# Sampled attention of a hybrid decoder step: summed pages requested two sequences ahead, page numbers loaded four at once

### Which function is being tuned?

```python
past_c = pool_cmp[layer, page_table].reshape(DB, nbp, BLOCK, 2, N_KV, HEAD_DIM)
summ = einsum('bnlcgd,cld->bncgd', past_c, w_cmp)            # weighted sums over blocks of 64 rows
p_c = masked_softmax(q . summ_keys)                          # attention to the 32 block sums
top = top_k(sum of p_c over the heads of a group)            # ranks the blocks: 15 best and the current one
o_s = softmax(q . keys of the chosen blocks) @ their values  # selected pages (pool_sel[page_table])
o_w = softmax(q . keys of the last 512 tokens) @ their values
o = g0 * o_c + g1 * o_s + g2 * o_w
```

### Which lines change?

SP's program for the stage is written anew; no other engine's is touched. The four page numbers of a slot are read together, ahead of its four DMAs. The summed pages run two sequences ahead: before the loop, those of sequence 1 are requested after `summed` of sequence 0; in turn b, SP waits for `summed` of b + 1 and then requests the summed pages of b + 2, c0 and c1 first, and c2 and c3 between the selected pages. The last two turns have no such pages, so the loop has six turns and the seventh is written out. The amount of data and the number of DMAs stay as they are.

```diff
 def load(name, cache, b):
+    first = b * NPG + 4 * int(name[1])
+    numbers = table[0:1, ds(first, 4)].bitcast(I32)
+    _, four = nc.values_load_multi_w_load_instructions(numbers, engines=[mybir.EngineType.SP], min_val=0, max_val=cache.shape[0] - 1)
     for j in range(4):
-        page = sp.value_load(table[0:1, ds(b * NPG + (4 * int(name[1]) + j), 1)].bitcast(I32), min_val=0, max_val=cache.shape[0] - 1)
-        sp.dma_start(slot[name][:, j:j + 1, :], cache[ds(page, 1), :, :]...).then_inc(landed[name], 16)
+        sp.dma_start(slot[name][:, j:j + 1, :], cache[ds(four[j], 1), :, :]...).then_inc(landed[name], 16)
...
-for q in Q:
-    load(f"c{q}", cmp_, 0)
+def summed_pages(qs, b):
+    for q in qs:
+        load(f"c{q}", cmp_, b)
+
+def selected_pages(q, b):
+    sp.wait_ge(PE.sem, PE.at(f"pv{q}", b))
+    settled(sp)
+    load(f"s{q}", sel_, b + 1)
+
+def turn(b, last_two):
+    if not last_two:
+        sp.wait_ge(summed, b * 1 + 2)
+        settled(sp)
+        summed_pages((0, 1), b + 2)
+    selected_pages(0, b)
+    selected_pages(1, b)
+    if not last_two:
+        summed_pages((2,), b + 2)
+    selected_pages(2, b)
+    if not last_two:
+        summed_pages((3,), b + 2)
+    selected_pages(3, b)
+    sp.wait_ge(PE.sem, PE.at("pvw", b))
+    settled(sp)
+    load_rest(b + 1)
+
+summed_pages(Q, 0)
 for q in Q:
     load(f"s{q}", sel_, 0)
 load_rest(0)
-with sp.Fori(0, LAST) as b:
-    sp.wait_ge(summed, b * 1 + 1)
-    settled(sp)
-    for q in Q:
-        load(f"c{q}", cmp_, b + 1)
-    for q in Q:
-        sp.wait_ge(PE.sem, PE.at(f"pv{q}", b))
-        settled(sp)
-        load(f"s{q}", sel_, b + 1)
-    sp.wait_ge(PE.sem, PE.at("pvw", b))
-    settled(sp)
-    load_rest(b + 1)
+sp.wait_ge(summed, 1)
+settled(sp)
+summed_pages(Q, 1)
+with sp.Fori(0, LAST - 1) as b:
+    turn(b, False)
+turn(LAST - 1, True)
```

More of the change, by code:

```diff
@@ L979, in load @@
                 def load(name, cache, b):
+                    first = b * NPG + 4 * int(name[1])
+                    numbers = table[0:1, ds(first, 4)].bitcast(I32)
+                    _, four = nc.values_load_multi_w_load_instructions(numbers, engines=[mybir.EngineType.SP], min_val=0, max_val=cache.shape[0] - 1)
                     for j in range(4):
-                        page = sp.value_load(table[0:1, ds(b * NPG + (4 * int(name[1]) + j), 1)].bitcast(I32), min_val=0, max_val=cache.shape[0] - 1)
-                        sp.dma_start(slot[name][:, j:j + 1, :], cache[ds(page, 1), :, :].rearrange("n t c -> t n c")).then_inc(landed[name], 16)
+                        sp.dma_start(slot[name][:, j:j + 1, :], cache[ds(four[j], 1), :, :].rearrange("n t c -> t n c")).then_inc(landed[name], 16)
                 def load_rest(b):
```

### Where does the old version spend its time?

One profiled execution on the slowest core, in us unless ns is written; L12 is line 12 of the kernel. 1 busy time (PEld: TensorE's weight loads), 2 busy tenths in 40 slices (PEclk: granted clock), 3 DMA queues, 4 the chain that ended last, 5 costly groups with the idle time before them and its releaser, 6 DMA issues. The chain is left out here.

```text
span 3198.0 us, 53896 instructions
## 1 busy us (share of the span) xinstructions
PE 2823.7 (88%) x19131; PEld 2363.0 (74%) x19131; DVE 1417.2 (44%) x2621; ACT 956.9 (30%) x1898; POOL 510.2 (16%) x616
## 2 busy tenths in 40 slices
PE   6898866565679889999999979898999989999999
PEld 4896653232379767677777757576999989999998
DVE  4542433233335345565555421004666643566642
ACT  3223322222233333332333211002444332344332
POOL 0000013424200033433433300000000000000000
PEclk9995557666689989999999989998999999999999
DMA  5730026565655212222222245532444444444453
GB/s 176 233 106 10 0 60 196 156 192 160 184 173 149 72 47 62 62 59 61 57 56 55 59 155 156 135 118 76 150 146 152 140 139 147 136 153 145 127 161 111
DMA packets 369287, 378.22 MB, mean 118 GB/s; under 512 B 37114, under 2 KB 329037, under 8 KB 367897
## 3 DMA queue, kind: packets, MB, share of 16 engines
q1 hardware_dynamic: 363444, 359.25, 38.2%
q0 software_dynamic: 1296, 13.11, 1.1%
q10 hardware_dynamic: 4438, 4.40, 0.5%
HBM read 357.00 MB, written 27.94 MB: 120 GB/s over the span
## 5 line engine op out<-in xcount | busy, mean ns | idle before, releaser
L229 DVE TENSOR_TENSOR ffn_lo<-ffn_raw,ffn_hi 128x1024 fp32r<-128x1024 f32 x264 | 319.6, 1223 | 365.7 <-ACT ffn_hi L225 365.5
L340 PE MATMUL bank<-n_hi,ffn_hi 128*128 128x320 f32 x1408 | 438.0, 311 | 14.9 <-DVE ffn_lo L229 14.9
L225 ACT CAST ffn_hi<-ffn_raw 128x1024 fp32r<-128x1024 f32 x264 | 275.6, 1048 | 557.3 <-PE bank L340 524.8
L340 PE MATMUL bank<-n_lo_ffn,ffn_hi 128*128 128x320 f32 x1408 | 436.8, 310 | 0.0
L340 PE MATMUL bank<-n_hi,ffn_lo 128*128 128x320 f32 x1408 | 436.6, 310 | 0.0
L340 PEld LDWEIGHTS bank<-n_hi,ffn_hi 128*128 128x128 f32 x1408 | 265.8, 189 | 16.2 <-issue 16.0
L340 PEld LDWEIGHTS bank<-n_lo_ffn,ffn_hi 128*128 128x128 f32 x1408 | 265.9, 189 | 0.0
L340 PEld LDWEIGHTS bank<-n_hi,ffn_lo 128*128 128x128 f32 x1408 | 265.8, 189 | 0.0
L340 PE MATMUL bank<-g_hi,ffn_hi 128*128 128x320 f32 x704 | 219.9, 312 | 13.5 <-DVE ffn_lo L229 13.5
L2010 POOL TENSOR_TENSOR gate_low<-work,gate_high 128x512 fp32r<-128x512 f32 x128 | 166.5, 1301 | 368.6 <-ACT gate_high L1892 368.5
L340 PE MATMUL bank<-g_lo,ffn_hi 128*128 128x320 f32 x704 | 218.9, 311 | 0.0
(11 more groups left out here) (393 smaller groups left out, 5772.2 us busy)
## 6 DMA issues: line engine op xcount, KB each, us to landing
ffn_raw<-w_up SPq DMA_DIRECT2D x176, 512.0 KB, 3.7
ffn_raw<-w_down SPq DMA_DIRECT2D x88, 512.0 KB, 3.6
ring_attention<-cache_kv_sel SPq DMA_DIRECT2D x128, 256.0 KB, 2.9
work<-w_in SPq DMA_DIRECT2D x128, 256.0 KB, 2.8
work<-cache_kv_cmp SPq DMA_DIRECT2D x96, 256.0 KB, 2.9
shift_raw<-w_in SPq DMA_DIRECT2D x48, 512.0 KB, 3.7
qkv_raw<-w_in SPq DMA_DIRECT2D x40, 512.0 KB, 4.3
ring_out<-w_out SPq DMA_DIRECT2D x16, 1024.0 KB, 5.4
```

The source lines that it names most:

```text
L225: self.nc.scalar.copy(self.hi[:, j % 4, :, 0:n], self.raw[:, j % 4, :, 0:n]).then_inc(self.rounded, 1)
L229: self.nc.vector.tensor_tensor(self.lo[:, j % 4, :, 0:n], self.raw[:, j % 4, :, 0:n], self.hi[:, j % 4, :, 0:n].bitcast(F32), ALU.subtract ...
L340: ins = nc.tensor.matmul(out, lhs, rhs, start=first and n == 0, stop=last and n == 2)
```

### How fast was the old version?

| | us |
|---|---|
| runs | 3208.2, 3206.62, 3202.91; median 3206.62 |
| profiled execution | 3200.9 |
| its span | 3198.0, granted clock 0.895 |
| PE busy | 2823.7 (88%) |
| DVE busy | 1417.2 (44%) |
| ACT busy | 956.9 (30%) |
| POOL busy | 510.2 (16%) |

### What happened to the run time?

The edit saved 1.8% of the run time.

| | median us | runs | ratio to before |
|---|---|---|---|
| before, same chip | 3204.76 | 3199.31 to 3208.2 (4) | |
| changed kernel | 3148.84 | 3141.98 to 3150.66 (4) | 0.9823 (95%: 0.9802 to 0.9844) |

The forecast was 3143 us, 63 less than the median then known; measured are 3148.84, 56 us less than before on the same chip. The span of the profiled execution fell from 3198.0 to 3140.1, by 57.9 us, and all of it lies in the sampled attention: its last matmul ends at 840.49 instead of 898.28.

The account below looks back on a forecast made before the run. A serial lap SP, POOL, PE, SP was taken to bound each 54.25 us turn. A 45.2 us turn saves 54.3 over six turns, plus 7 and 1.5 in first and last pass: 63 us, giving 3143; 8-in-10 range 3103 to 3182.

Parts of the forecast that it names:

- The lap before: Loop over sequences: SP requests, POOL multiplies, PE sums and releases SP, all serial, 54.3 us a turn.
- SP's group: SP's four page requests with their numbers: 3.3 us taken, between 2.7 (one stall shared by four) and 4.55 (nothing shared).
- that rival: Reading four numbers at once saves nothing on SP: groups of 4.55 us, turn 52.4, 13 us less, 3194; chance 12%.
- X: In each turn, the end of the block sums of sequence b+1, from which summed pages of b+2 are requested.
- k0: PE's transposition of the keys of the first selected slot: could begin at X + 9.9, loses about 2.9 us waiting.
- ranking: DVE's ranking, beginning 9.2 us after k0, at X + 22.0; four two-operand operations of 1.23 us.
- s3: The fourth selected slot of four pages, requested by SP: forecast to land at X + 29.2.
- k3: PE's transposition of the keys of s3, standing ahead of the score: forecast to have its pages only at X + 29.2.
- score: PE's score that needs the ranking: X + 31.0 by the pages, X + 33.3 with the collision.
- The collision: POOL's multiplications delay DVE's two-operand ranking operations: 3.6 us taken, 0 to 6, putting the score 2.3 later than s3 allows.
- The sum: Whole kernel: six turns 54.3 us less, first pass 7, last pass 1.5, together 63 us.
- The slower rival: SP becomes the bound: costs from 1.55 us a page; at 1.8, turn 62.1, kernel 47 longer, 3254; chance 4%.

Follow-up runs that it names:

- run with the numbers only: Kernel before, with only the page-number load replaced: four numbers read at once, the old order of requests kept; 3170.85 us, ratio 0.9889.
- the run gave 3202: Changed kernel with the new order of requests but the old load, one page number at a time; 3202.42 us, ratio 0.9995.
- the run without the multiplication: Changed kernel with POOL's multiplication of the summed pages by w_cmp left out, POOL only passing the signal on; 3131.99 us, ratio 0.9776.
- the mix tried last: Changed kernel with requests s0, s1, c0, s2, c1, s3, window, c2, c3: 3156.22 us with the range check, 3104.34 us without it.

### Why was the prediction right, step by step?

- **The lap before** was read rightly. The run with the numbers only kept it and shortened it by what SP saved in it.
- **SP's group**: 3.3 us taken, 3.5 as the estimate of load records in a row, 3.5 to 3.7 measured. The reason given was wrong: the load is one record for four numbers (0.30 us), as the 2.7 us estimate had it, but the range checks are not shared. So the 0.62 us of one number were no single stall: some 0.25 of them were the check, and the agreement that the prediction noted there was one of the sum only. That SP saves on the numbers at all was named a condition of the gain. It is the condition: with 4.8 us a group nothing was left, and I had priced that rival at 3194 where the run gave 3202.
- **The places in the turn**, in us after X, predicted and measured in the turn shown: k0 12.8 and 14.9; ranking 22.0 and 23.3; s3 landed 29.2, k3 33.6; score 33.3 and 35.3; end of the key phase 40.0 and 41.3; block sums 5.2 and 3.6; turn 45.2 and 44.9 (mean 45.8). The pages came later than reckoned, by 0.3 us a group and by a landing of 3.6 us (median) instead of 2.9. What follows the score gave 2.3 us back, 0.7 in the key phase and 1.6 in the sums. Those took less than my lower bound of 4.2: they ran at the high clock, and the records of groups that follow each other overlap (1.06 us long, 0.88 from start to start at 790.67), so durations must not be added up.
- **The collision**: 3.6 us taken, 3.8 measured (10.5 us from the start of the ranking's copy to the end of the bias, 6.7 before). Its size was right and its role was not: I had it last by 2.3 us, and the run without the multiplication shows that s3 and k3 were last, with 0.4 us between. That the turn still came out within 0.6 us of the forecast is partly luck: I had the path through the pages 4.3 us too early (31.0 for 35.3), the collision, wrongly on the path, covered 2.3 of it, and the shorter rest of the turn the other 2.0. The trace agrees with the lock that the Trainium skill names ("SBUF — State Buffer", section on the two separate sides): an instruction of DVE waited 0.94 us, less than one POOL instruction (1.23). The bias operation, which has one tensor operand, was held up too, 1.09 for 0.18 us.
- **The sum**: six turns 54.3 predicted and 51.1 measured, first pass 7 and 5.9 (the first sums inside the loop end at 519.7, before at 503.90 + 19.7 + 1.9 = 525.5), last pass 1.5 and 0.8 (46.2 us instead of 47.0): 63 and 57.8.
- **The slower rival** had the wrong point from which it decides. By my reckoning SP had to cost 1.55 us a page; the runs put the break-even at 1.2 us a page (4.8 a group), almost the price of the kernel before. The slack on which the low chance of 4% rested was not there; the lower price of the numbers kept the change clear of that point.

### What carries over to other kernels?

When several engines form a lap, a request moved out of it gains only until the next serial stretch, here one queue's issue work between a release and the last item that is needed; count that stretch in items times price, and compare it with the lap, not the queue's total work with the turn. Where two bounds lie within a microsecond of each other, taking away the hidden one alone shows next to nothing (0.4 us a turn here, 3.6 once SP's pace no longer held it back), so an experiment that takes both is needed. Look at the cheap instructions on a queue (range checks, number loads) before its order: requesting the summed pages two sequences ahead paid 2 us at 4.8 us a group and 22 at 3.6, and the mix tried last cost 7 us at 3.6 and paid 23 at 2.6.

### What did the runs show of the hardware?

- A bounds check on a loaded register costs the issuing queue some 0.25 us; a load of four numbers 0.30 us, hardly more than one of one (0.27).
- Time from issue to landing of a 256 KB page grows as requests come closer. Median over the summed and selected pages, by us a group: 2.6 at 7.2, 2.9 at 4.6, 3.6 at 3.6, 4.3 at 2.6 and 5.7 at 2.2. So the 2.9 us read from the kernel before were too low for the changed one.
- With nothing but issue in the way, 256 KB pages came at 331 to 403 GB/s, at a DMA share of 0.92 and 1.05; the prediction had scaled up to 322 for this stage.
- Two-operand DVE instructions of 1.23 us took 2.17 us each beside POOL's 1.23 us multiplications, and POOL's eight took 13.8 instead of 9.8 us. The reduction (1.22 us) and the masks, which have one operand in PSUM (1.29 us for two), took as long as without POOL.
